# Gate and up of sixteen experts: the tokens' high and low parts as one 512-column operand

## The chip, the cores and the metric

One core of a Trainium2 chip runs the whole program. The metric is the device time of one execution in microseconds, lower is better. TensorE is called PE, VectorE DVE, ScalarE ACT, GpSimd POOL and SyncE SP, as the profile does.

## The reference

A hybrid layer (gated linear attention and RWKV-7), then a layer with a short convolution, then an expert-choice feed-forward over 2048 tokens of width 1024. Only the last part is touched:

```
aff = softmax(h @ w_router)                    # 2048 tokens, 16 experts
g, idx = top_k(transpose(aff), 256)            # each expert takes 256 tokens
xs  = h[idx]                                   # 16 x 256 x 1024
hid = silu(xs @ w_gate) * (xs @ w_up)          # 16 x 256 x 1024
ys  = (hid @ w_down) * g
out = zeros.at[idx].add(ys)
```

Everything is float32.

## The kernel before

`experts` (line 2560 on) runs the sixteen experts one after the other. Each has twelve weight chunks of 128 x 2048: gate and up alternate in chunks 0 to 7 (256 hidden columns each), down is in 8 to 11. Since the products use fp32r, each operand is split in a high part and a low rest, and a product is three passes, low weight by high data, high by low, high by high (`passes`, lines 2618 to 2622, used for gate, up and down alike). ACT makes a chunk's high part (L2612), DVE subtracts it from the loaded chunk for the low part (L2616). Six split buffers of each kind and four load buffers rotate; SP issues a load as soon as the low part of the chunk four before it is done.

**PE.** Gate and up run over eight blocks of 128 hidden columns (f = 0 to 7), each with two halves (gate, up), each half 8 x 3 products of 256 tokens into the first half of a bank: bank `2*(f%2)` for gate, the next for up. So even and odd blocks have banks of their own, and block f waits until DVE has multiplied block f-2 (semaphore `hid`). Before block 4, PE makes the list of the next expert's tokens from one-hot marks (`made.multiply`, L2541). After block 7 it waits for the last multiplication, transposes the next expert's 256 gathered tokens into banks 0 to 3 (`turn_tokens`, L2629, 16 transposes, half h in banks 2h and 2h+1), and runs down: per f 4 x 3 products of 512 columns into banks 4 to 7.

**ACT** for each f, in program order: silu of gate's bank (L2781), the hidden block's high part (L2783), and behind every odd f the high parts of two chunks six ahead (L2612). Then the next tokens' high parts (L2771), and in the down stage four more chunks, each as PE frees a buffer.

**DVE** for each f, in program order: four one-hot marks for the next expert if f is below 4 (L2532), at f=4 the two short reductions of the list (L2547, L2548), the multiplication silu times up's bank (L2830), the hidden block's low part (L2832), and behind every odd f the low parts of two chunks. Then the next tokens' low parts (L2809), four chunks' low parts, and after down the scaled rows of y (L2853).

Experts 0 to 14 are a loop, the last is written out behind it. It has no marks, no list and no turn of tokens. POOL gathers the next tokens and scatters y.

Of the kernel before, what the change touches and what calls it, by code (L numbers as in the profile page):

```python
# [16 lines left out]
ALU = mybir.AluOpType  # L17
ACT = mybir.ActivationFunctionType
AX = mybir.AxisListType

P = 128
T = 2048
D = 1024
KD = D // P
# [65 lines left out]
def sb(nc, ctx, name, shape, dt=F32):  # L90
    return ctx.enter_context(nc.sbuf_tensor(f"{ctx.name}_{name}", shape, dt))
# [2468 lines left out]
def experts(nc, k, wg, wu, wd, aff, idx_all, gate_all, out):  # L2560
# [9 lines left out]
    F32R = mybir.dt.float32r  # L2570
    with Phase("ex") as ctx:
        s = semaphores(nc, ctx, ["row", "load0", "load1", "load2", "load3", "hi", "lo", "used", "turned", "x_hi", "x_lo", "gu", "silu",
                                 "hid", "hid_hi", "hid_lo", "y", "ys", "idx", "gates", "consts", "parts", "at", "now", "hot", "listed", "chosen", "gate", "first"])
        gathered = [ctx.enter_context(nc.semaphore(f"gathered{h}")) for h in range(2)]
        sent = [ctx.enter_context(nc.semaphore(f"sent{h}")) for h in range(2)]
        mark = sb(nc, ctx, "mark", [P, 1])
# [1 line left out]
        w_hi = [sb(nc, ctx, f"w_hi{i}", [P, W], F32R) for i in range(SPLIT)]  # L2578
        w_lo = [sb(nc, ctx, f"w_lo{i}", [P, W], F32R) for i in range(SPLIT)]
        xg = sb(nc, ctx, "x_gathered", [P, 2, D])  # L2580
        x_hi = sb(nc, ctx, "x_hi", [P, KD, CAP], F32R)
        x_lo = sb(nc, ctx, "x_lo", [P, KD, CAP], F32R)
        h_hi = sb(nc, ctx, "hid_hi", [P, KD, CAP], F32R)
        h_lo = sb(nc, ctx, "hid_lo", [P, KD, CAP], F32R)
        sl = sb(nc, ctx, "silu", [P, 2, CAP])
        hid = sb(nc, ctx, "hidden", [P, 2, CAP])
        ys = sb(nc, ctx, "y", [P, 2, D])
        g2 = sb(nc, ctx, "g2_row", [P, D])
        idx = sb(nc, ctx, "idx", [P, 2, 2], U32)
# [28 lines left out]
        def passes(psum, lh, ll, rh, rl, first, last):  # L2618

            nc.tensor.matmul(psum, ll, rh, start=first, stop=False)  # L2620
            nc.tensor.matmul(psum, lh, rl, start=False, stop=False)  # L2621
            return nc.tensor.matmul(psum, lh, rh, start=False, stop=last)  # L2622

        def turn_tokens(pe):
            for h in range(2):
                for b in range(2):
                    for j in range(4):
                        kb = 4 * b + j
                        mm = nc.tensor.transpose(bank[2 * h + b][:, j * P:(j + 1) * P], xg[:, h, kb * P:(kb + 1) * P], k.ident[:])  # L2629
                    mm.then_inc(s["turned"], 1)  # L2630
# [36 lines left out]
        with nc.Block() as block:  # L2667
# [50 lines left out]
            @block.tensor  # L2718
            def _(pe):
                for h in range(2):  # L2720
                    pe.wait_ge(gathered[h], 16)
                turn_tokens(pe)

                def turn(e, last):
                    pe.wait_ge(s["x_lo"], e * 4 + 4)
                    for f in range(KD):
                        q = f // 2
                        if f == 4 and not last:
                            pe.wait_ge(s["ys"], e * 2 + 1)
                            made.multiply(pe, e + 1)  # L2730
                        if f >= 2:
                            pe.wait_ge(s["hid"], e * KD + f - 1)
                        for half in range(2):
                            c = 2 * q + half
                            if f % 2 == 0:
                                pe.wait_ge(s["lo"], e * CH + c + 1)
                            for kb in range(KD):
                                o = kb * 256 + (f % 2) * P
                                mm = passes(bank[2 * (f % 2) + half][:, 0:CAP], w_hi[c % SPLIT][:, o:o + P], w_lo[c % SPLIT][:, o:o + P],
                                            x_hi[:, kb, :], x_lo[:, kb, :], kb == 0, kb == KD - 1)  # L2740
                            mm.then_inc(s["gu"], 1)
                    if not last:

                        pe.wait_ge(s["hid"], e * KD + KD)
                        for h in range(2):
                            pe.wait_ge(gathered[h], e * 16 + 32)
                        turn_tokens(pe)
                    pe.wait_ge(s["ys"], e * 2 + 1)
                    if not last:
                        pe.wait_ge(s["gate"], e + 2)  # L2750
                    for f in range(KD):
                        c = 8 + f // 2
                        pe.wait_ge(s["hid_lo"], e * KD + f + 1)
                        if f % 2 == 0:
                            pe.wait_ge(s["lo"], e * CH + c + 1)
                        for h in range(2):
                            hs = slice(h * P, (h + 1) * P)
                            for b in range(2):
                                o = (f % 2) * D + b * 512
                                mm = passes(bank[4 + 2 * h + b][:], h_hi[:, f, hs], h_lo[:, f, hs], w_hi[c % SPLIT][:, o:o + 512],  # L2760
                                            w_lo[c % SPLIT][:, o:o + 512], f == 0, f == KD - 1)
                        if f % 2:
                            mm.then_inc(s["y"], 1)
                with pe.Fori(0, NE - 1) as e:
                    turn(e, False)
                turn(NE - 1, True)

            @block.scalar
            def _(act):
                def keep(n, at, src):  # L2770
                    nc.scalar.activation(x_hi[at], src, ACT.Copy).then_inc(s["x_hi"], 1)  # L2771

                def first(n, at, src):
                    act.wait_ge(s["turned"], n + 1)
                    keep(n, at, src)
                each_turned(first)

                def turn(e, last):
                    for f in range(KD):
                        act.wait_ge(s["gu"], e * 2 * KD + 2 * f + 1)  # L2780
                        nc.scalar.activation(sl[:, f % 2, :], bank[2 * (f % 2)][:, 0:CAP], ACT.Silu).then_inc(s["silu"], 1)  # L2781
                        act.wait_ge(s["hid"], e * KD + f + 1)
                        nc.scalar.activation(h_hi[:, f, :], hid[:, f % 2, :], ACT.Copy).then_inc(s["hid_hi"], 1)  # L2783
                        if f % 2:
                            for c in (f - 1, f):
                                if last and c + SPLIT >= CH:
                                    continue

                                act.wait_ge(s["gu"], e * 2 * KD + 2 * f + 2)
                                wrap = (e + 1, c + SPLIT - CH) if c + SPLIT >= CH else (e, c + SPLIT)  # L2790
                                split_hi(act, *wrap)
                    if not last:
                        def following(n, at, src):
                            act.wait_ge(s["turned"], e * 4 + 5 + n)
                            keep(n, at, src)
                        each_turned(following)
                        for d in range(4):
                            act.wait_ge(s["y"], e * 4 + d + 1)
                            split_hi(act, e + 1, 2 + d)
                with act.Fori(0, NE - 1) as e:  # L2800
                    turn(e, False)
                turn(NE - 1, True)

            @block.vector
            def _(dve):
# [13 lines left out]
                def turn(e, last):  # L2819
                    for f in range(KD):  # L2820
                        if not last and f < 4:
                            if f == 0:
                                made.begin(dve, e + 1)
                            for n in range(4):
                                made.mark(dve, 4 * f + n)
                        if not last and f == 4:
                            made.keep(dve, e + 1)
                        dve.wait_ge(s["gu"], e * 2 * KD + 2 * f + 2)
                        dve.wait_ge(s["silu"], e * KD + f + 1)  # L2829
                        nc.vector.tensor_tensor(hid[:, f % 2, :], sl[:, f % 2, :], bank[2 * (f % 2) + 1][:, 0:CAP], ALU.mult).then_inc(s["hid"], 1)  # L2830
                        dve.wait_ge(s["hid_hi"], e * KD + f + 1)
                        nc.vector.tensor_tensor(h_lo[:, f, :], hid[:, f % 2, :], h_hi[:, f, :].bitcast(F32), ALU.subtract).then_inc(s["hid_lo"], 1)  # L2832
                        if f % 2:
                            for c in (f - 1, f):
                                if last and c + SPLIT >= CH:
                                    continue
                                wrap = (e + 1, c + SPLIT - CH) if c + SPLIT >= CH else (e, c + SPLIT)
                                split_lo(dve, *wrap)
# [142 lines left out]
```

## Time and profile before

| | |
|---|---|
| median of 3 runs | 3572.96 us (3571.43 to 3576.19) |
| profiled execution, span from first to last instruction | 3570.0 us |
| profiled execution's own time | not given; the median of the runs is 2.96 us above its span |
| mean granted TensorE clock | 0.973 |
| PE, DVE, ACT, POOL busy | 94%, 54%, 38%, 16% of the span |
| first product of the experts | 2409.3 us into the span |

A line of the timeline gives an instruction's start, its duration, engine, source line, operation, output and inputs, the shapes, how many neighbours were merged, and in brackets the engine's idle time before it with what ended it. Matmuls are pipelined and their ends are modelled, so the distance between starts is what a product costs.

### The profile page before, as it was taken

To read this page: it belongs to the slowest core of one execution; us is meant where nothing else is said; L and a number is where in the kernel's file an instruction comes from. 1 tells how busy PE (TensorE), PEld (TensorE's weight loads), DVE (VectorE), ACT (ScalarE), POOL (GpSimd) and SP (SyncE) were. 2 spreads that over 40 slices of the span, in tenths; PEclk is the share of its full clock that TensorE was granted. 3 is DMA by queue.
4 is the path that set the end of the run, shared out by engine and by line. 5 is a ranking of instruction groups with operands and counts; after the bars stand their busy time and mean duration, and the time that the engine had idled before them with its cause. 6 is when DMAs were issued, how large, how long until landed. Compare 5 with 4: busy or idle time off the path is not lost. (4 is left out here: it accounts for less than half of the span.)

```text
span 3570.0 us, 75034 instructions
## 1 busy us (share of the span) xinstructions
PE 3353.1 (94%) x31456; PEld 2882.7 (81%) x31456; DVE 1936.9 (54%) x3309; ACT 1366.7 (38%) x1927; POOL 560.6 (16%) x792
## 2 busy tenths in 40 slices
PE   7999999999799998989999989929999999999997
PEld 5788888787577877878888878829999999999997
DVE  4666667666544655652122146575655565556553
ACT  5445454444256664320000013314444444444442
POOL 3455555555000000000000000000000100010001
PEclk9999999999899999999999999959999999999999
DMA  4221212211234434421111144335666666666662
GB/s 142 55 82 56 84 54 62 82 50 38 82 119 142 142 107 142 135 65 40 48 29 46 48 143 154 135 127 182 205 207 211 200 204 208 211 199 202 210 209 74
DMA packets 361076, 439.96 MB, mean 123 GB/s; under 512 B 15093, under 2 KB 300053, under 8 KB 359957
## 3 DMA queue, kind: packets, MB, share of 16 engines
q1 hardware_dynamic: 351640, 403.19, 34.5%
q0 software_dynamic: 9216, 33.56, 4.0%
q8 instruction: 172, 2.82, 0.3%
q14 instruction: 48, 0.39, 0.0%
HBM read 369.58 MB, written 67.13 MB: 122 GB/s over the span
## 5 line engine op out<-in xcount | busy, mean ns | idle before, releaser
L2620 PE MATMUL bank<-ex_x_hi,ex_w_lo 128*128 128x256 f32 x2048 | 581.7, 284 | 3.6 <-DVE ex_x_lo L2809 3.6
L2621 PE MATMUL bank<-ex_x_lo,ex_w_hi 128*128 128x256 f32 x2048 | 580.4, 283 | 0.0
L2622 PE MATMUL bank<-ex_x_hi,ex_w_hi 128*128 128x256 f32 x2048 | 580.2, 283 | 0.0
L2616 DVE TENSOR_TENSOR ex_w_lo<-ex_w_loaded,ex_w_hi 128x2048 fp32r<-128x2048 f32 x190 | 429.5, 2289 | 239.9 <-ACT ex_w_hi L2612 235.5
L2612 ACT ACTIVATE ex_w_hi<-ex_w_loaded 128x2048 fp32r<-128x2048 f32 x192 | 359.7, 1905 | 226.6 <-PE bank L2622 183.9
L2620 PEld LDWEIGHTS bank<-ex_x_hi,ex_w_lo 128*128 128x128 f32 x2048 | 393.8, 192 | 4.6 <-issue 4.0
L2621 PEld LDWEIGHTS bank<-ex_x_lo,ex_w_hi 128*128 128x128 f32 x2048 | 393.9, 192 | 0.6
L2622 PEld LDWEIGHTS bank<-ex_x_hi,ex_w_hi 128*128 128x128 f32 x2048 | 393.9, 192 | 0.0
L2688 POOL CAST ex_idx<-moe_idx_all 128x2 uint32 (+1 forms) x16 | 3.0, 186 | 1802.2 <-POOLq L79 1487.0
L264 PE MATMUL bank<-columns_columns_hi,weights_weights_lo 128*128 128x512 f32 x544 | 226.8, 417 | 9.4 <-DVE columns_columns_lo L848 4.4
L266 PE MATMUL bank<-columns_columns_hi,weights_weights_hi 128*128 128x512 f32 x544 | 214.1, 394 | 0.0
L265 PE MATMUL bank<-columns_columns_lo,weights_weights_hi 128*128 128x512 f32 x544 | 213.7, 393 | 0.0
L2783 ACT ACTIVATE ex_hid_hi<-ex_hidden 128x256 fp32r<-128x256 f32 x128 | 53.4, 417 | 415.3 <-DVE ex_hidden L2830 415.3
L759 ACT ACTIVATE rw_E<-bank 128x256 f32<-128x256 f32 x160 | 61.0, 381 | 378.4 <-PE bank L371 378.4
L2620 PE MATMUL bank<-ex_w_hi,ex_hid_lo 128*128 128x512 f32 x512 | 200.6, 392 | 0.0
L2622 PE MATMUL bank<-ex_w_hi,ex_hid_hi 128*128 128x512 f32 x512 | 199.4, 389 | 0.0
L2621 PE MATMUL bank<-ex_w_lo,ex_hid_hi 128*128 128x512 f32 x512 | 199.3, 389 | 0.0
L2290 PE MATMUL bank<-hidden_hT_split,sc_w_hi 128*128 128x512 f32 x512 | 199.2, 389 | 0.0
L1149 POOL TENSOR_TENSOR weights_weights_lo<-plain_weights,weights_weights_hi 128x1024 fp32r<-128x1024 f32 x67 | 164.2, 2450 | 207.6 <-ACT weights_weights_hi L613 207.5
L2289 PE MATMUL bank<-sc_x_hi,sc_w_lo 128*128 128x512 f32 x384 | 149.4, 389 | 0.0
L2291 PE MATMUL bank<-sc_x_hi,sc_w_hi 128*128 128x512 f32 x384 | 149.4, 389 | 0.0
L2830 DVE TENSOR_TENSOR ex_hidden<-ex_silu,bank 128x256 f32<-128x256 f32 x128 | 53.4, 417 | 166.4 <-PE bank L2622 166.4
(458 smaller groups left out, 8266.0 us busy)
## 6 DMA issues: line engine op xcount, KB each, us to landing
ex_w_loaded<-in_wg SPq DMA_DIRECT2D x64, 1024.0 KB, 5.4
ex_w_loaded<-in_wu SPq DMA_DIRECT2D x64, 1024.0 KB, 6.4
ex_w_loaded<-in_wd SPq DMA_DIRECT2D x64, 1024.0 KB, 5.1
plain_weights<-in_w_in SPq DMA_DIRECT2D x70, 512.0 KB, 4.6
gl_ada_tile<-in_ada_w SPq DMA_DIRECT2D x48, 512.0 KB, 4.2
plain_columns<-hT_dram SPq DMA_DIRECT2D x14, 1024.0 KB, 7.4
sc_w_loaded<-in_sc_w_in SPq DMA_DIRECT2D x23, 512.0 KB, 6.5
plain_columns<-in_x SPq DMA_DIRECT2D x16, 512.0 KB, 5.8
```

The source lines that it names most:

```text
L264: nc.tensor.matmul(psum, lo[:, kb, :], h_hi[:, :, at], start=(kb == 0), stop=False)
L265: nc.tensor.matmul(psum, hi[:, kb, :], h_lo[:, :, at], start=False, stop=False)
L266: mm = nc.tensor.matmul(psum, hi[:, kb, :], h_hi[:, :, at], start=False, stop=(kb == KD - 1))
L1149: nc.gpsimd.tensor_tensor(w_lo[n % 3], wraw[n % 3], w_hi[n % 3].bitcast(F32), ALU.subtract).then_inc(s["w_lo"], 1)
L2289: nc.tensor.matmul(psum, w_lo[i][:, kb, :], x, start=(kb == 0), stop=False)
L2290: nc.tensor.matmul(psum, w_hi[i][:, kb, :], hT[:, kb, of(q)], start=False, stop=False)
L2291: mm = nc.tensor.matmul(psum, w_hi[i][:, kb, :], x, start=False, stop=(kb == KD - 1))
L2612: nc.scalar.activation(w_hi[c % SPLIT][:], raw[:, c % LOADED, :], ACT.Copy).then_inc(s["hi"], 1)
L2616: nc.vector.tensor_tensor(w_lo[c % SPLIT][:], raw[:, c % LOADED, :], w_hi[c % SPLIT][:].bitcast(F32), ALU.subtract).then_inc(s["lo"], 1)
L2620: nc.tensor.matmul(psum, ll, rh, start=first, stop=False)
L2621: nc.tensor.matmul(psum, lh, rl, start=False, stop=False)
L2622: return nc.tensor.matmul(psum, lh, rh, start=False, stop=last)
```

## The change

In gate and up the tokens' high and low parts lie side by side, 256 columns each, in one tensor. The high weights then multiply both in one product of 512 columns, which fills the bank, and the low weights multiply the high tokens into the bank's first half. A half-block has 16 products in place of 24. The bank's halves have to be added: ACT copies the second half to SBUF, DVE adds the first half to it. ACT takes silu of that sum, and DVE multiplies with the sum of up. Besides, the wait ahead of the transposes is split: half 0 (banks 0 and 1) waits for the multiplication of f=6, half 1 for that of f=7.

```diff
-        x_hi = sb(nc, ctx, "x_hi", [P, KD, CAP], F32R)
-        x_lo = sb(nc, ctx, "x_lo", [P, KD, CAP], F32R)
+        x_both = sb(nc, ctx, "x_hi_and_lo", [P, KD, 2, CAP], F32R)
+        x_hi, x_lo = x_both[:, :, 0, :], x_both[:, :, 1, :]
...
+        sums = sb(nc, ctx, "gate_and_up", [P, 2, 2, CAP])
...
-        def turn_tokens(pe):
+        def two_sums(psum, lh, ll, r_both, rh, first, last):
+
+            nc.tensor.matmul(psum, lh, r_both, start=first, stop=False)
+            return nc.tensor.matmul(psum[:, 0:CAP], ll, rh, start=False, stop=last)
+
+        def turn_tokens(pe, ready=None):
             for h in range(2):
+                if ready is not None:
+                    pe.wait_ge(s["hid"], ready + h)
                 for b in range(2):
...
-                                mm = passes(bank[2 * (f % 2) + half][:, 0:CAP], w_hi[c % SPLIT][:, o:o + P], w_lo[c % SPLIT][:, o:o + P],
-                                            x_hi[:, kb, :], x_lo[:, kb, :], kb == 0, kb == KD - 1)
+                                mm = two_sums(bank[2 * (f % 2) + half], w_hi[c % SPLIT][:, o:o + P], w_lo[c % SPLIT][:, o:o + P],
+                                              x_both[:, kb, :, :].rearrange("p a t -> p (a t)"), x_hi[:, kb, :], kb == 0, kb == KD - 1)
                             mm.then_inc(s["gu"], 1)
                     if not last:
 
-                        pe.wait_ge(s["hid"], e * KD + KD)
                         for h in range(2):
                             pe.wait_ge(gathered[h], e * 16 + 32)
-                        turn_tokens(pe)
+                        turn_tokens(pe, e * KD + KD - 1)
...
                         act.wait_ge(s["gu"], e * 2 * KD + 2 * f + 1)
-                        nc.scalar.activation(sl[:, f % 2, :], bank[2 * (f % 2)][:, 0:CAP], ACT.Silu).then_inc(s["silu"], 1)
+                        nc.scalar.activation(sums[:, f % 2, 0, :], bank[2 * (f % 2)][:, CAP:2 * CAP], ACT.Copy).then_inc(s["of_lo"], 1)
+                        act.wait_ge(s["summed"], e * 2 * KD + 2 * f + 1)
+                        nc.scalar.activation(sl[:, f % 2, :], sums[:, f % 2, 0, :], ACT.Silu).then_inc(s["silu"], 1)
+                        act.wait_ge(s["gu"], e * 2 * KD + 2 * f + 2)
+                        nc.scalar.activation(sums[:, f % 2, 1, :], bank[2 * (f % 2) + 1][:, CAP:2 * CAP], ACT.Copy).then_inc(s["of_lo"], 1)
                         act.wait_ge(s["hid"], e * KD + f + 1)
...
-                        dve.wait_ge(s["gu"], e * 2 * KD + 2 * f + 2)
+                        for half in range(2):
+                            at = sums[:, f % 2, half, :]
+                            dve.wait_ge(s["of_lo"], e * 2 * KD + 2 * f + half + 1)
+                            nc.vector.tensor_tensor(at, at, bank[2 * (f % 2) + half][:, 0:CAP], ALU.add).then_inc(s["summed"], 1)
+                        dve.wait_ge(s["summed"], e * 2 * KD + 2 * f + 2)
                         dve.wait_ge(s["silu"], e * KD + f + 1)
-                        nc.vector.tensor_tensor(hid[:, f % 2, :], sl[:, f % 2, :], bank[2 * (f % 2) + 1][:, 0:CAP], ALU.mult).then_inc(s["hid"], 1)
+                        nc.vector.tensor_tensor(hid[:, f % 2, :], sl[:, f % 2, :], sums[:, f % 2, 1, :], ALU.mult).then_inc(s["hid"], 1)
```

The two new semaphores, `of_lo` and `summed`, join the list of names.

## Rows read from the trace of the kernel before

**Rows 1.** Busy time, one expert's period: us, PE, PEld, DVE, ACT, POOL, clock, DMA

```profile
2983.12:3054.61 71.49, 70.70 (x529) 66.69 (x528) 42.29 (x57) 31.16 (x33) 6.14 (x8) 1.00 0.64 205
```

**Rows 2.** Chain of waits, 2987 to 3060 us, by line

```profile
by line: PE bank L2621 31.8%; PE bank L2620 31.8%; PE bank L2622 31.6%; PE bank L2629 2.7%; PE bank L2541 1.1%; DVE ex_hidden L2830 0.6%; issue 0.4%; DVEq L2829 0.1%
```

**Rows 3.** Timeline of PE: start, us, line, operands

```profile
2983.12 0.28 PE L2620 MATMUL bank<-ex_x_hi,ex_w_lo 128*128 128x256 f32 x1
...
3006.15 0.96 PE L2541 MATMUL bank<-ex_parts_now,ex_one_hot 128*128 128x5 bf16 x32
...
3042.82 0.39 PE L2622 MATMUL bank<-ex_w_hi,ex_hid_hi 128*128 128x512 f32 x1
...
3054.38 0.39 PE L2622 MATMUL bank<-ex_w_hi,ex_hid_hi 128*128 128x512 f32 x1
...
3055.08 0.28 PE L2621 MATMUL bank<-ex_x_lo,ex_w_hi 128*128 128x256 f32 x1
...
3061.92 0.28 PE L2621 MATMUL bank<-ex_x_lo,ex_w_hi 128*128 128x256 f32 x1
```

**Rows 4.** Timeline of DVE, same expert, 2987 to 3014 us

```profile
2987.85 2.73 DVE L2853 SCALAR_TENSOR_TENSOR ex_y<-bank,ex_gates,ex_g_row 128x512 f32<-128x512 f32 x4 [0.21 <-DVE ex_gates L2846]
...
2990.57 0.19 DVE L2528 COPY ex_parts_now<-ex_token_parts 128x80 bf16 x1
2990.79 0.88 DVE L2532 TENSOR_SCALAR ex_one_hot<-ex_one_to,ex_place_now 128x256 bf16<-128x256 bf16 x4
2991.58 0.41 DVE L2830 TENSOR_TENSOR ex_hidden<-ex_silu,bank 128x256 f32<-128x256 f32 x1
2992.48 0.43 DVE L2832 TENSOR_TENSOR ex_hid_lo<-ex_hidden,ex_hid_hi 128x256 fp32r<-128x256 f32 x1 [0.48 <-ACT ex_hid_hi L2783]
2992.82 0.87 DVE L2532 TENSOR_SCALAR ex_one_hot<-ex_one_to,ex_place_now 128x256 bf16<-128x256 bf16 x4
2994.92 0.42 DVE L2830 TENSOR_TENSOR ex_hidden<-ex_silu,bank 128x256 f32<-128x256 f32 x1 [1.23 <-PE bank L2622]
...
3002.04 0.87 DVE L2532 TENSOR_SCALAR ex_one_hot<-ex_one_to,ex_place_now 128x256 bf16<-128x256 bf16 x4
3002.82 0.41 DVE L2830 TENSOR_TENSOR ex_hidden<-ex_silu,bank 128x256 f32<-128x256 f32 x1
...
3013.56 0.15 DVE L2547 TENSOR_REDUCE moe_idx_all<-bank 128x4 f32 x1
...
3013.70 0.41 DVE L2830 TENSOR_TENSOR ex_hidden<-ex_silu,bank 128x256 f32<-128x256 f32 x1
```

**Rows 5.** Timeline of ACT, same expert, block 0 into block 1

```profile
2992.03 0.42 ACT L2783 ACTIVATE ex_hid_hi<-ex_hidden 128x256 fp32r<-128x256 f32 x1 [5.10 <-DVE ex_hidden L2830]
2992.35 0.37 ACT L2781 ACTIVATE ex_silu<-bank 128x256 f32<-128x256 f32 x1
```

**Rows 6.** Timeline, all engines, end of gate and up

```profile
3030.36 0.42 DVE L2830 TENSOR_TENSOR ex_hidden<-ex_silu,bank 128x256 f32<-128x256 f32 x1 [3.07 <-PE bank L2622]
...
3031.02 1.94 PE L2629 MATMUL bank<-moe_ident,ex_x_gathered 128*128 128x128 f32 x16 [0.79 <-DVE ex_hidden L2830]
...
3032.72 0.48 PE L2620 MATMUL bank<-ex_w_hi,ex_hid_lo 128*128 128x512 f32 x1
```

**Rows 7.** Timeline of DVE, first expert, its first and last multiplication

```profile
2417.36 0.42 DVE L2830 TENSOR_TENSOR ex_hidden<-ex_silu,bank 128x256 f32<-128x256 f32 x1 [7.13 <-PE bank L2622]
...
2458.54 0.42 DVE L2830 TENSOR_TENSOR ex_hidden<-ex_silu,bank 128x256 f32<-128x256 f32 x1 [3.08 <-PE bank L2622]
```

**Rows 8.** Busy time of two earlier stretches, columns as rows 1

```profile
1143.00:1152.00 9.00, 6.66 (x36) 6.03 (x36) 6.97 (x7) 8.96 (x11) 0.00 (x0) 0.81 1.00 280
978.00:986.00 8.00, 5.26 (x24) 4.08 (x23) 4.93 (x6) 6.90 (x9) 0.00 (x0) 1.00 0.09 35
```

**Rows 9.** Waits of PE in those stretches: us in total, times, longest

```profile
PE bank L1334 <- DVE columns_columns_lo L1691: 2.3, 1, 2.3
PE bank L1310 <- DVE gl_q_in L1751: 2.7, 1, 2.7
```

More of the change, by code:

```diff
@@ L2572, in experts @@
         s = semaphores(nc, ctx, ["row", "load0", "load1", "load2", "load3", "hi", "lo", "used", "turned", "x_hi", "x_lo", "gu", "silu",
-                                 "hid", "hid_hi", "hid_lo", "y", "ys", "idx", "gates", "consts", "parts", "at", "now", "hot", "listed", "chosen", "gate", "first"])
+                                 "of_lo", "summed", "hid", "hid_hi", "hid_lo", "y", "ys", "idx", "gates", "consts", "parts", "at", "now", "hot", "listed", "chosen", "gate", "first"])
         gathered = [ctx.enter_context(nc.semaphore(f"gathered{h}")) for h in range(2)]
```

## The prediction

> **What bounds the kernel now.** I read the stretch of the experts first, one expert at a time: from the first gate product of one to that of the next lie 71.49 us, TensorE (PE) is busy for 70.70 of them, VectorE (DVE) for 42.29, ScalarE (ACT) for 31.16, at the full granted clock [rows 1]. The chain of waits over the same expert says that the busy share is the limit: some 95% of it is the three product lines L2620 to L2622 [rows 2]. So the matmuls decide, and the other engines have room, on average. The timelines then give the spacing of the products [rows 3] and the places where DVE and ACT stand beside them [rows 4, 5]; the end of an expert's gate and up, where PE waits for the last hidden block, is in [rows 6].
>
> Read there that DVE works in program order, as ACT does: in an even column block f it writes four one-hot marks (f below 4), multiplies, and subtracts; in an odd one the two large splits follow. The product of f=2 at about 3002.8 comes right behind the splits of f=1 and the marks, with no wait for PE: here DVE is already the later one [rows 4].
>
> **What the products give.** 51 spacings of 512 columns between 3042.82 and 3054.38 are 226.7 ns each; 57 of 256 columns between 3055.08 and 3061.92 are 120.0 ns [rows 3]. The 256 more columns cost 106.7 ns, 2.4 columns per ns, so each product has 13.3 ns besides its columns. Three products of 256 (360 ns) become one of 512 and one of 256 (346.7 ns): the columns stay, one fixed part goes. 16 experts x 16 half-blocks x 8 = 2048 groups x 13.3 ns = 27.3 us of PE, 1.71 us per expert. No row shows a group of mixed widths: it lies between 320 ns, its columns alone, and 360, if nothing is saved; I take the sum of the two spacings.
> The Trainium skill (TensorE: Matmul & The Clock Gate, Back-to-back issue gap) has a warm spacing of N/2.4 + 2.5 ns; by that 2048 x 2.5 ns = 5.1 us would go, an estimate. The trace disagrees, at 120.0 and 226.7 ns against 109 and 216.
>
> **What is added behind them.** Both halves of a bank must be added before silu, and before the multiplication. ACT copies the second half out, DVE adds, ACT takes silu, ACT copies the up block's second half, DVE adds, DVE multiplies. Where DVE comes late already, the time from DVE being free to the start of the multiplication, which was nothing, becomes a chain X, priced by nearest rows:
> - gate's addition (same shape as the multiplication, 0.41 us) to silu's start: 0.45 us, as from the multiplication at 2991.58 to ACT at 2992.03 [rows 4, 5].
> - silu to the next copy on ACT: 0.32 us between starts, as from 2992.03 to 2992.35 [rows 5]; at most silu's own 0.37.
> - the copy of up's half to its addition: 0.37 us for reading a bank, as silu did [rows 5], and some 0.05 for the hand-over, 0.42; bounds 0.40 and, by the subtraction that starts 0.45 after the hidden block's copy [rows 4, 5], 0.45.
> - up's addition to the multiplication, both on DVE with a semaphore between: 0.41 plus a hand-over. It is 0.03 behind the copy of 0.19 us at 2990.57 (marks start at 2990.79), but 0.21 before the rows of y, where two more waits stand behind the first [rows 4]. Here one more wait (silu) does: I take 0.12, so 0.53; bounds 0.44 and 0.63.
>
> X = 0.45 + 0.32 + 0.42 + 0.53 = 1.72 us; bounds 1.61 and 1.91.
> The Trainium skill (VectorE: DVE Perf Modes, The DRAIN you can't avoid) says that a semaphore between two vector operations costs nothing extra; by that X would be 1.60, an estimate, and the sum below 13 us lower. The 0.21 us before y speak against it.
>
> The copy of gate's half costs nothing: ACT can issue it behind the hidden copy, 0.32 after it, so it ends about 1.2 us behind the multiplication, and DVE comes free after 1.24. Its cover is DVE's subtraction; where marks follow it has 0.79 us more. A table load for silu, once per expert, falls into f=0, where ACT stood idle for 5.10 us until DVE came [rows 5]. The loads on SP wait for the splits' low parts, which come up to 3 us later; each is issued a pair of blocks or more (13 us) before its chunk is split, so I cost this at nothing. Behind ACT's new wait for the addition stand its other copies and the large splits, behind DVE's waits the low parts; both delays are in the chain below, since DVE's low parts wait for ACT's high ones in the odd blocks' 7.12 us.
>
> **DVE's chain in one expert.** From rows of before [rows 4]: marks to the multiplication 0.79 (2990.79 to 2991.58), four times, 3.16; the two short reductions at f=4, 0.14; from the multiplication to the next block's first work 1.24 in even blocks (2991.58 to 2992.82), four times, 4.96; in odd ones with two splits 7.12 (2994.92 to 3002.04), three times, 21.36. Sum 29.62, and with 8 X = 13.76: 43.38 us to the start of f=7's multiplication. DVE starts 7.67 us behind PE's first product (2990.79 against 2983.12 [rows 3, 4]), since the rows of y come first. So the last multiplication starts 51.05 us after the first product; before it was 47.24 (3030.36), set by PE [rows 6].
>
> PE meanwhile does f=0 to 3 in 4 x 16 x 346.7 ns = 22.2 us, then wants the place list, whose last four marks DVE begins at 7.67 + 11.97 + 3 X = 24.8 (11.97 being the steps above up to there) and ends 0.9 later; with the second half of the list (half of 0.96 us [rows 3]) block 4 starts at about 26.2, and four blocks end at 48.4. A result is seen some 0.3 later, and copy and addition take 0.42 + 0.53 = 0.95 more, so PE would allow the multiplication at 49.6. DVE is last, by 1.4 us.
>
> Behind it: from the multiplication to the transposes 0.66, 16 transposes until the down products 1.70 (3030.36, 3031.02, 3032.72 [rows 6]). With the split wait the first eight transposes run early, so 0.66 + 0.85 = 1.51 instead of 2.36. Down and its end don't change, 21.89 us (3032.72 to the next expert's first product, 3054.61). Period: 51.05 + 1.51 + 21.89 = 74.45 us, 2.96 more than 71.49.
>
> **Sum.** Expert 0 has no rows of y ahead: its first multiplication (2417.36 [rows 7]) waits for PE and comes 0.95 later, then 28.83 + 7 X = 40.87 go to its last one, 2459.2 where it was 2458.54: +0.6. Then 14 periods x 2.96 = 41.4; the fifteenth turn of tokens -0.85; the last expert has no marks, and there PE is last again: -1.7. Together +39.5 us. The profiled span is 3570.0, so 3609.5; the median of the runs is 2.96 above that span, and I add as much: **3612.5 us**. About 0.2% (7 us) is what a measurement can tell from no change.
>
> X counts 8 x 14 = 112 times: its bounds move the sum by -12 and +21 us, 3600 to 3634. The bounds of the mixed group change nothing: at 360 ns PE's four last blocks end 0.85 us later, inside the 1.4 by which DVE is late; at 320 nothing waits for what PE gains.
>
> **Rivals.**
> - *PE stays the bound, faster.* If the additions cost less than X = 1.15 us per block, less than two additions and a hand-over, DVE is done before PE: the last multiplication starts at 47.24 - 1.71 + 0.95 = 46.48, the period is 69.88, 1.61 shorter; 15 x 1.61 + 1.7 = 26 us less, 3547. For it: DVE is busy for only 42.29 of 71.49 us. Against it: that room lies in the down stage, not in gate and up. It breaks even at X = 1.35. Chance 0.12.
> - *Near break-even*, X about 1.35, or an order of ACT and DVE that hides part of a hand-over: 3573, 3560 to 3585. Chance 0.08.
> - *The clock falls too.* PE idles some 3.5 us at the place list, between small products, and about 2.1 us between the two groups of transposes (the first, behind f=6's multiplication at 48.09, ends at 48.09 + 0.66 + 0.85 = 49.6; the second starts at 51.71). Idle PE of 2.3 us at 1145 brought a stretch of 9 us to a mean of 0.81; 2.7 us near 980 left 8 us at 1.00 [rows 8, 9]. A mean of 0.81 over 9 us is 3.4 us at the lower level, 1.2 in place of 2.4 GHz, so 1.7 us of work lost; 14 times 24 us, 3636. Before, the turn of tokens and the place list passed at full clock [rows 1]. Chance 0.23.
> - *The change doesn't shorten the group* (360 ns as before): PE would then allow the last multiplication at 50.5, still ahead of DVE's 51.05. The result is the forecast's, so it has no chance of its own.
>
> **How the numbers follow.** The forecast, DVE's chain with the clock held, has 0.57; its own range is 3600 to 3634. Slower by over 0.2%: 0.57 + 0.23 and a part of the break-even case, 0.81. Same: 0.05. Faster: 0.12 and 0.02. The range leaves out the faster rival (0.12) and the top of the clock's case: 3574 to 3642.
>
> **What would show it.** In the profile after: products in groups of 346.7 ns; an addition group of 256 instructions near 0.41 us; 8 multiplications per expert with no wait for PE ahead of nearly any; PE waiting for the marks after f=3 and for the hidden block between two groups of eight transposes; a period near 74.5 us between first gate products, and a DVE chain of 43.4 us. I am wrong if the period is under 71.49, if DVE's multiplications still wait for PE, or if X measures under 1.35.

## The result and the profile after

The changed kernel takes 3625.82 us (median of 4 runs, 3624.99 to 3628.88) against 3573.21 before: 1.0149 times as long, 95% interval 1.0137 to 1.0161. The profiled span went from 3570.0 to 3623.3 us, 53.3 more.

The page of the kernel after, its first part (busy time, share of the span, instructions) and the costliest groups that are new:

```profile
span 3623.3 us, 71645 instructions
...
PE 3368.7 (93%) x29408; PEld 2793.5 (77%) x29408; DVE 2038.7 (56%) x3565; ACT 1472.6 (41%) x2198; POOL 557.1 (15%) x792
...
L2842 DVE TENSOR_TENSOR ex_gate_and_up<-ex_gate_and_up,bank 128x256 f32<-128x256 f32 x256 | 106.9, 418 | 118.7 <-ACT ex_gate_and_up L2792 113.9
```

PE has 2048 products fewer and DVE 256 additions of 418 ns more. The idle time ahead of the additions, 113.9 us of it until ACT's copy of up's half (L2792), is a wait that the kernel before didn't have. The same expert as in [rows 1], from its first product to the next expert's, and below it the stretch from the place list into block 4 (columns as in [rows 1]):

```profile
3011.07:3086.35 75.28, 72.01 (x402) 61.28 (x400) 48.64 (x73) 37.84 (x50) 5.92 (x8) 0.98 0.62 195
3036.50:3043.50 7.00, 6.96 (x46) 5.94 (x47) 4.26 (x8) 4.98 (x6) 0.00 (x0) 0.76 0.09 36
```

The period is 75.28 us in place of 71.49, PE waits for over 3 of them, and the granted clock, which stood at 1.00, falls to a mean of 0.76 over 7 us. Waits of PE in this period (us in total, times, longest):

```profile
PE bank L2541 <- DVE ex_one_hot L2532: 2.1, 1, 2.1
PE bank L2637 <- DVE ex_hidden L2845: 1.1, 1, 1.1
```

Both are waits for DVE: for the marks of block 3 and for the last hidden block. DVE's timeline of that expert (start, duration, idle time before it in brackets), blocks 0 and 1, block 5, and the last multiplication; it answers to [rows 4]:

```profile
3018.75 0.87 DVE L2532 TENSOR_SCALAR ex_one_hot<-ex_one_to,ex_place_now 128x256 bf16<-128x256 bf16 x4
3019.54 0.41 DVE L2842 TENSOR_TENSOR ex_gate_and_up<-ex_gate_and_up,bank 128x256 f32<-128x256 f32 x1
3020.71 0.42 DVE L2842 TENSOR_TENSOR ex_gate_and_up<-ex_gate_and_up,bank 128x256 f32<-128x256 f32 x1 [0.75 <-ACT ex_gate_and_up L2792]
3021.26 0.43 DVE L2845 TENSOR_TENSOR ex_hidden<-ex_silu,ex_gate_and_up 128x256 f32<-128x256 f32 x1
...
3025.02 0.42 DVE L2845 TENSOR_TENSOR ex_hidden<-ex_silu,ex_gate_and_up 128x256 f32<-128x256 f32 x1
...
3047.36 0.43 DVE L2845 TENSOR_TENSOR ex_hidden<-ex_silu,ex_gate_and_up 128x256 f32<-128x256 f32 x1
...
3048.62 0.41 DVE L2842 TENSOR_TENSOR ex_gate_and_up<-ex_gate_and_up,bank 128x256 f32<-128x256 f32 x1
3050.79 0.42 DVE L2842 TENSOR_TENSOR ex_gate_and_up<-ex_gate_and_up,bank 128x256 f32<-128x256 f32 x1 [1.76 <-ACT ex_gate_and_up L2792]
3051.33 0.43 DVE L2845 TENSOR_TENSOR ex_hidden<-ex_silu,ex_gate_and_up 128x256 f32<-128x256 f32 x1
...
3063.14 0.43 DVE L2845 TENSOR_TENSOR ex_hidden<-ex_silu,ex_gate_and_up 128x256 f32<-128x256 f32 x1
```

X can be read off directly, from gate's addition to the multiplication: 3019.54 to 3021.26, 1.72 us. X's steps are 0.45 us from gate's addition to silu (3019.54 to 3019.99), 0.32 to ACT's copy of up's half, 0.40 to up's addition and 0.55 to the multiplication. ACT's side of them:

```profile
3019.99 0.42 ACT L2790 ACTIVATE ex_silu<-ex_gate_and_up 128x256 f32<-128x256 f32 x1 [3.80 <-DVE ex_gate_and_up L2842]
3020.31 0.36 ACT L2792 ACTIVATE ex_gate_and_up<-bank 128x256 f32<-128x256 f32 x1
```

Neither addition nor multiplication of block 0 waits for PE. Only in block 5 does the second addition wait longer, 1.76 in place of 0.75 us. Setting the starts of the multiplications against the first product (3011.07), with the prediction's own sums:

| block | 0 | 1 | 4 | 5 | 7 |
|---|---|---|---|---|---|
| predicted, us | 10.18 | 13.93 | 36.29 | 39.25 | 51.05 |
| measured, us | 10.19 | 13.95 | 36.29 | 40.26 | 52.07 |

The forecast chain holds to 0.02 us up to block 4 and loses 1.0 in block 5. PE's timeline shows why, at the place list and behind it (L2541 is the list, L2627 and L2628 the long and the short product), then the turn of tokens:

```profile
3033.68 0.46 PE L2541 MATMUL bank<-ex_parts_now,ex_one_hot 128*128 128x5 bf16 x12
3036.23 1.17 PE L2541 MATMUL bank<-ex_parts_now,ex_one_hot 128*128 128x5 bf16 x20 [2.10 <-DVE ex_one_hot L2532]
3037.26 0.47 PE L2627 MATMUL bank<-ex_x_hi_and_lo,ex_w_hi 128*128 128x512 f32 x1
...
3038.79 0.63 PE L2627 MATMUL bank<-ex_x_hi_and_lo,ex_w_hi 128*128 128x512 f32 x1
3039.22 0.41 PE L2628 MATMUL bank<-ex_x_hi_and_lo,ex_w_lo 128*128 128x256 f32 x1
3039.43 0.63 PE L2627 MATMUL bank<-ex_x_hi_and_lo,ex_w_hi 128*128 128x512 f32 x1
...
3041.70 0.39 PE L2627 MATMUL bank<-ex_x_hi_and_lo,ex_w_hi 128*128 128x512 f32 x1
3041.93 0.28 PE L2628 MATMUL bank<-ex_x_hi_and_lo,ex_w_lo 128*128 128x256 f32 x1
3042.04 0.40 PE L2627 MATMUL bank<-ex_x_hi_and_lo,ex_w_hi 128*128 128x512 f32 x1
...
3061.47 1.03 PE L2637 MATMUL bank<-moe_ident,ex_x_gathered 128*128 128x128 f32 x8
3063.62 1.09 PE L2637 MATMUL bank<-moe_ident,ex_x_gathered 128*128 128x128 f32 x8 [1.11 <-DVE ex_hidden L2845]
3064.47 0.48 PE L2621 MATMUL bank<-ex_w_hi,ex_hid_lo 128*128 128x512 f32 x1
```

After 3.6 us with little but small products, a group of two products takes 640 ns (3038.79 to 3039.43), and some 350 again from 3041.70 on: the lower level of the clock, in one stretch in each of experts 1 to 14. By the mean of 0.76 over 7 us it costs PE 1.7 us of work. Up's product of block 5 ends late; By the prediction's own sums PE was 0.7 us ahead of DVE there (its product seen at 26.2 + 32 x 0.3467 + 0.3 = 37.6, DVE ready for the copy at 39.25 - 0.95 = 38.3), so the other 1.0 us reaches the end. From the last multiplication to down it is now 1.33 us (3063.14 to 3064.47), 2.36 in [rows 6].

### The profile page after: what moved, and what is told of

It reads as the page before. It is cut to its first block and busy times, and to the rows that moved or that the text cites. A ratio compares the mean times of both kernels' runs of the same rounds, so it can differ in the third digit from the quotient of the medians.

```text
span 3623.3 us, 71645 instructions
## 1 busy us (share of the span) xinstructions
PE 3368.7 (93%) x29408; PEld 2793.5 (77%) x29408; DVE 2038.7 (56%) x3565; ACT 1472.6 (41%) x2198; POOL 557.1 (15%) x792
## 3 DMA queue, kind: packets, MB, share of 16 engines
q1 hardware_dynamic: 351640, 403.19, 34.5%
## 5 line engine op out<-in xcount | busy, mean ns | idle before, releaser
L2627 PE MATMUL bank<-ex_x_hi_and_lo,ex_w_hi 128*128 128x512 f32 x2048 | 746.1, 407 | 3.9 <-DVE ex_x_hi_and_lo L2820 3.9
L2628 PE MATMUL bank<-ex_x_hi_and_lo,ex_w_lo 128*128 128x256 f32 x2048 | 585.4, 286 | 0.0
L2627 PEld LDWEIGHTS bank<-ex_x_hi_and_lo,ex_w_hi 128*128 128x128 f32 x2048 | 396.5, 194 | 100.9 <-issue 4.3
L2628 PEld LDWEIGHTS bank<-ex_x_hi_and_lo,ex_w_lo 128*128 128x128 f32 x2048 | 398.9, 195 | 0.6
L2842 DVE TENSOR_TENSOR ex_gate_and_up<-ex_gate_and_up,bank 128x256 f32<-128x256 f32 x256 | 106.9, 418 | 118.7 <-ACT ex_gate_and_up L2792 113.9
L2790 ACT ACTIVATE ex_silu<-ex_gate_and_up 128x256 f32<-128x256 f32 x128 | 53.5, 418 | 264.8 <-DVE ex_gate_and_up L2842 263.1
L2242 ACT ACTIVATE sc_w_hi<-sc_w_loaded 128x1024 fp32r<-128x1024 f32 x16 | 16.8, 1058 | 286.4 <-PE bank L2291 286.4
L264 PEld LDWEIGHTS bank<-columns_columns_hi,weights_weights_lo 128*128 128x128 f32 x544 | 102.9, 189 | 33.6 <-issue 6.2
```

The lines of the kernel that those rows point to most:

```text
L264: nc.tensor.matmul(psum, lo[:, kb, :], h_hi[:, :, at], start=(kb == 0), stop=False)
L2627: nc.tensor.matmul(psum, lh, r_both, start=first, stop=False)
L2628: return nc.tensor.matmul(psum[:, 0:CAP], ll, rh, start=False, stop=last)
L2842: nc.vector.tensor_tensor(at, at, bank[2 * (f % 2) + half][:, 0:CAP], ALU.add).then_inc(s["summed"], 1)
```

## The experiments

All medians stand beside the kernel before on the same chip, 3573 us; ratios are of those runs. The theory is that in gate and up the chain of ACT and DVE (X, 1.72 us per block) ends last, so that what PE gains is hardly seen, and that the clock adds what the chain alone does not explain. There are three rivals: the products are not shorter; the added work costs by itself, wherever it lies; the lost time is PE's. Edits are shown in short.

**Each half of the change alone.** First the changed kernel without the additions (it leaves out the addition of the banks' second halves, and the copies):

```diff
-    act: copy, wait summed, silu(sums), wait gu, copy
+    act: silu(bank[2 * (f % 2)][:, 0:CAP])
-    dve: two additions; hid = sl * sums
+    dve: hid = sl * bank[2 * (f % 2) + 1][:, 0:CAP]
```

> Leaves out the additions: silu and the multiplication read the banks' first halves again, so the product of high weights and low tokens is computed and not used. My theory (the products got shorter, VectorE's chain of additions eats more than they give): PE sets the end again, the last multiplication starts at 47.24 - 1.71 = 45.5 us after the first product, the period is 45.5 + 1.33 + 21.88 = 68.7 us against 71.48, the run 3531 us (14 x 2.75 + 2.5 + 1.7 less than 3573). Rival (a group of 512 and 256 columns is not shorter than three of 256): only the split wait is left, period 70.4, 3558 us. By the Trainium skill's fixed part of 2.5 ns: 3553 us.

Measured: 3538.35 us, 0.9901 (0.9885 to 0.9918), period 69.24. It has the split wait too. Then the kernel before with only the wait ahead of the transposes split:

```diff
-                        pe.wait_ge(s["hid"], e * KD + KD)
-                        turn_tokens(pe)
+                        turn_tokens(pe, e * KD + KD - 1)
```

> The kernel before with the split wait ahead of the transposes alone, three products and no additions. My theory: the eight transposes of half 0 leave the path, 1.03 us per expert as the profile after shows (2.36 to 1.33 us from the last multiplication to down), 15 times: 3557.5 us, period 70.45. Rival (the transposes' time was hidden behind the wait for the gathered tokens or comes back in down): 3573 us.

Measured: 3558.61 us, 0.9956 (0.9939 to 0.9972), period 70.49. One expert of each, the first without additions (columns as in [rows 1]):

```profile
2893.50:2962.74 69.24, 69.24 (x401) 59.56 (x400) 42.21 (x57) 31.17 (x33) 6.13 (x8) 1.00 0.66 212
2833.73:2904.22 70.49, 70.49 (x529) 66.69 (x528) 42.22 (x57) 31.16 (x33) 6.14 (x8) 1.00 0.66 208
```

So the split wait is worth 1.0 us per expert, and the products another 1.25, not 1.71. The distance between long products of the run without additions, in blocks 0 to 3 and 4 to 7:

```profile
2894.19 0.40 PE L2627 MATMUL bank<-ex_x_hi_and_lo,ex_w_hi 128*128 128x512 f32 x1
...
2898.43 0.40 PE L2627 MATMUL bank<-ex_x_hi_and_lo,ex_w_hi 128*128 128x512 f32 x1
...
2917.36 0.40 PE L2627 MATMUL bank<-ex_x_hi_and_lo,ex_w_hi 128*128 128x512 f32 x1
...
2938.86 0.40 PE L2627 MATMUL bank<-ex_x_hi_and_lo,ex_w_hi 128*128 128x512 f32 x1
```

12 groups lie in the first pair, 353.3 ns each, 62 in the second, 346.8. The forecast's 346.7 holds here only behind the place list; 64 x 6.7 + 64 x 13.2 ns give 1.27 us. That PE gains is shown, and the rival of no gain falls. The 2.5 ns that the Trainium skill gives besides the columns for a single warm product (TensorE: Matmul & The Clock Gate, Back-to-back issue gap) would make it 5.1 us in all, an estimate; the trace disagrees, as the two runs above lie 20.3 us apart.

**The order alone.** The changed kernel, with the same instructions, ACT's two copies ahead of silu:

```diff
-    copy(gate); wait summed; silu; wait gu; copy(up)
+    copy(gate); wait gu; copy(up); wait summed; silu
```

> The changed kernel with ScalarE's two copies ahead of silu, nothing else moved, so silu and up's addition run side by side and X falls from 1.72 to about 0.9 us. My theory (X decides, threshold 1.35 for break-even, 1.15 for PE): PE sets the end again, last multiplication at about 47.1, period 47.1 + 1.33 + 21.88 = 70.3 us, run 3555 us. Rival (the loss is the added work itself, 256 additions and 256 copies, or PE's lower clock, not the order of the hand-overs): the work is the same, 3610 to 3626 us.

Measured: 3559.80 us, 0.9961 (0.9947 to 0.9975), 66 us less than the changed kernel with as many instructions on each engine. Its DVE, block 0 of one expert:

```profile
2912.59 0.75 DVE L2842 TENSOR_TENSOR ex_gate_and_up<-ex_gate_and_up,bank 128x256 f32<-128x256 f32 x2
2913.49 0.43 DVE L2845 TENSOR_TENSOR ex_hidden<-ex_silu,ex_gate_and_up 128x256 f32<-128x256 f32 x1 [0.15 <-ACT ex_silu L2792]
```

X is 0.90 us: up's addition runs while ACT takes silu. (In blocks 1, 5 and 7 the second addition waits longer, for a copy that waits for PE.) The period is 70.5 to 70.9, and the clock holds in experts 1 to 14. Of the 87 us that the additions cost (3625.82 against 3538.35), 66 were the order of the hand-overs with the lower clock that came with it; 21 are left.

**The place list later.** The changed kernel with `made.multiply` on PE and `made.keep` on DVE at block 5 in place of 4:

```diff
-                        if f == 4 and not last:
+                        if f == 5 and not last:
...
-                        if not last and f == 4:
+                        if not last and f == 5:
```

> The changed kernel with the place list made ahead of block 5 in place of block 4, on PE and VectorE. My theory for the 0.85 to 1.0 us by which f=5's multiplication is later than my chain says: PE idles at the list until the marks of f=3 are written, the granted clock falls, block 4 and 5 run slower and up's product of f=5 comes late. With the list one block later PE waits 2 us there instead of 4, the clock holds, f=5's multiplication starts at 39.25 and the last at 51.05, period 74.26, run 3613 us. Rival (block 5 is late for another reason, an engine's order or a load): 3626 us.

Measured: 3624.95 us, 1.014 (1.0123 to 1.0156), by the total a miss: it is the rival's number. The trace shows that both are half right. In experts 1 to 14 block 5 multiplies 39.25 us and block 7 51.05 us after the first product, as the chain without the clock has it. But the clock now falls at the turn of tokens, in every second expert. Busy time of that stretch in two experts in sequence:

```profile
2608.00:2616.00 8.00, 5.83 (x29) 4.82 (x28) 4.54 (x8) 5.38 (x8) 0.00 (x0) 0.79 0.58 193
2683.00:2691.00 8.00, 5.62 (x35) 4.55 (x34) 3.89 (x9) 5.17 (x9) 0.00 (x0) 1.00 0.70 231
```

The periods alternate between 74.25 and 75.8 us. PE waited 1.87 us between the two groups of transposes in both. So with the clock at 1.00 block 5 is not late; the place where the clock falls moved, and the sum stayed.

**PE's gain taken away, the additions kept.** In seven of the eight groups of a half-block the long product is two of 256 columns:

```diff
-            nc.tensor.matmul(psum, lh, r_both, start=first, stop=False)
+            if first: nc.tensor.matmul(psum, lh, r_both, start=True, stop=False)
+            else: two products of 256 columns, one into each half of the bank
```

> The changed kernel with its additions, but in seven of the eight groups of a half-block the 512-column product is two of 256 again, so PE gets none of what the change gives there (three products of 120 ns, 360 ns a group). My theory (the chain of VectorE and ScalarE ends gate and up, PE's time does not): only block 5's product, which is already last by 0.85 to 1.0 us where the clock falls, comes some 0.3 us later; period 75.5 us, run 3626 to 3632 us. Rival (PE's own time still counts in full): what the products gave, 1.25 us per expert as the run without additions shows, is added, 3645 us.

Measured: 3629.71 us, 1.0158 (1.0141 to 1.0174), 4 us more than the changed kernel, with intervals that overlap. By the spacings above the long products of those groups save PE 0.75 to 1.1 us per expert, 12 to 18 us in all, so most of what they give is unseen there.

**One more instruction on DVE, in both kernels.** An addition of 128x256 whose result nobody reads, ahead of DVE's wait in each block. The kernel before writes it to a spare tile, as below; the changed kernel writes it to the hidden block, which the multiplication then overwrites:

```diff
+                        nc.vector.tensor_tensor(spare, g2[:, 0:CAP], g2[:, CAP:2 * CAP], ALU.add)
```

> The changed kernel with one more addition of 128x256 on VectorE per block, ahead of gate's addition, on data that nobody needs. My theory (VectorE is last in gate and up): some 0.33 us per block, 8 in the chain of an expert, 2.6 us less the up to 1.0 that block 5 waits for its product anyway: period 77 to 77.8 us, run 3648 to 3662 us. Rival (PE or its clock is last): 3626 us.

> The same additional instruction in the kernel before, ahead of VectorE's wait for the product. My theory (VectorE has room for it there, since it waits for PE in five of eight blocks): nothing, 3573 us, period 71.48. Rival (busy time on VectorE costs wherever it is): 15 x 2.6 = 40 us more, 3613 us.

Measured: in the changed kernel 3667.33 us, 1.0264 (1.0243 to 1.0284), 41.5 us more, and above the range that I gave; in the kernel before 3572.64, 1.0001 (0.999 to 1.0011). In the kernel before the trace shows where it goes (L2829 is the extra addition):

```profile
3003.27 0.42 DVE L2829 TENSOR_TENSOR ex_spare<-ex_g_row 128x256 f32<-128x256 f32 x1
3003.61 0.42 DVE L2832 TENSOR_TENSOR ex_hidden<-ex_silu,bank 128x256 f32<-128x256 f32 x1
...
3005.64 0.42 DVE L2829 TENSOR_TENSOR ex_spare<-ex_g_row 128x256 f32<-128x256 f32 x1
3006.88 0.42 DVE L2832 TENSOR_TENSOR ex_hidden<-ex_silu,bank 128x256 f32<-128x256 f32 x1 [0.83 <-PE bank L2623]
```

Block 2's multiplication moves back by 0.33 us; block 3's only waits less for PE, 0.83 us where it was 1.51. In the changed kernel nothing takes it up: in experts 1 to 14 the multiplication of block 0 starts 10.52 us behind the first product in place of 10.18, and that of block 7, where the clock leaves it alone, 53.74 in place of the chain's 51.05. That is 2.69 us in an expert, 38 in fourteen. Expert 0 is 3.6 us longer besides, with two more stretches at the lower clock; the experts begin 1.9 us later, which is within what the runs differ by there. The lower clock takes about as much from experts 1 to 14 as before.

**What is left on the path, removed.** Both copies first and the list later together:

> Both copies ahead of silu, and the place list one block later. My theory (with X near 0.9, PE is last again but for 0.45 us at the place list, where it waits for the marks of block 3): that wait goes, period 70.1 to 70.5 against 70.5 to 70.9, run 3553 us. Rival (a clock that falls at the turn of tokens, as with the list later and X at 1.72): up to 1.5 us in every second expert, 3562 to 3570 us.

Measured: 3552.96 us, 0.9942 (0.9925 to 0.9958), period 70.18, the clock at 1.00 in each of experts 1 to 14. Then also the transposes behind down's first block in place of ahead of it, so that PE waits for no hidden block, and the same move, split wait included, in the kernel before with its three products:

```diff
                     for f in range(KD):
+                        if f == 1 and not last:
+                            for h in range(2): pe.wait_ge(gathered[h], e * 16 + 32)
+                            turn_tokens(pe, e * KD + KD - 1)
                         c = 8 + f // 2
```

> Copies ahead of silu, list one block later, and the 16 transposes behind down's first block in place of ahead of it, so that PE waits for no hidden block at the end of gate and up (what is left of the additions on the path, about 0.9 us per expert). My theory: down starts right behind the last product at about 45.7 us, period 45.7 + 21.9 + 1.75 for the transposes = 69.3 us against 70.18, run 3540 us, faster than the kernel before and than the split wait alone. Rival (the transposes cost more inside down, or VectorE's low parts of the tokens now come too late for the splits behind them): 3553 us or more.

> The kernel before with its three products, the transposes behind down's first block and nothing else. My theory: there only 0.66 us of waiting stood ahead of the transposes, of which the split wait took most; the last product starts at 46.84, period 46.96 + 21.9 + 1.75 = 70.6 us, run 3559 us, no better than the split wait alone. So what the longer products are worth with the additions hidden is the distance of the run above to this one, 19 us. Rival: both gain alike, and the distance is under 7 us.

Measured: 3541.86 us, 0.991 (0.9894 to 0.9927), and 3559.24, 0.9961 (0.9946 to 0.9975). One expert of each:

```profile
2832.71:2902.05 69.34, 69.34 (x401) 59.57 (x400) 48.17 (x73) 38.01 (x50) 6.15 (x8) 1.00 0.67 212
2836.11:2906.62 70.51, 70.51 (x530) 66.64 (x528) 42.20 (x57) 31.15 (x33) 6.13 (x8) 1.00 0.66 208
```

PE is busy for the whole period in both, 69.34 and 70.51 us. With the additions hidden, the longer products are worth 17.4 us, and the first of these versions is faster than both kernels, 0.9% under the kernel before.

## Why the prediction was right, and where not

- *The products.* Forecast 13.3 ns per group, 1.71 us per expert. Measured, in the run without additions, 6.7 ns in blocks 0 to 3 and 13.2 in blocks 4 to 7, 1.25 us per expert. The term was too large; as foreseen, little of it was seen while DVE was last.
- *X.* Forecast 1.72 (1.61 to 1.91), measured 1.72. The part with the widest bounds, from one vector operation to the next on the same engine, was put at 0.53 and is 0.54 to 0.55 (3020.71 to 3021.26). The step before it, put at 0.42, is 0.40 (3020.31 to 3020.71): that the sum fits to 0.01 us is luck, its steps fit to 0.02. In the Trainium skill (VectorE: DVE Perf Modes, The DRAIN you can't avoid) a semaphore between vector copies costs nothing extra; with that the last step would be the operation's 0.42 alone, and the trace disagrees. ACT loads its tables twice per expert in place of once (1.28 us each, at 3013.21 and 3014.90), which the forecast did not have; silu of block 0 still waits 3.80 us behind them, so it costs nothing.
- *DVE's chain.* Right to 0.02 us through block 4. That it ends the stage is shown twice over, by the extra instruction (41.5 us in one kernel, none in the other) and by the two copies in another order (66 us).
- *The clock.* Here the likeliest case failed: it said that the clock holds. The rival did happen together with the chain, in each of experts 1 to 14. Of the two places that it names it was the place list, and only 0.85 to 1.0 us lay on the path; in expert 1 the lower level lasted longer and cost 1.95. The rival's 1.7 us per expert counted the whole loss. The forecast put this term at nothing, and it is 14 us, as much as the 13 between 3612.5 and the result. That the result still lies within 3600 to 3634 is luck: those bounds are X's, X came out in their midst, and no term of that range was the clock's.
- *The turn of tokens.* 1.33 us where 1.51 was forecast: 0.18 x 15 = 2.7 us better. From the multiplication to the transposes it is 0.48 us (3063.14 to 3063.62), not 0.66; the 0.85 of eight transposes holds.
- *The first and the last expert.* Expert 0's last multiplication comes 1.95 us later where +0.6 was forecast: the sum let DVE's chain run from block 0 on, but in block 1 the second addition still waits 2.35 us, for a copy that waits for PE, so that block takes 5.53 us in place of 3.75; the first multiplication comes 0.5 earlier than forecast. The last expert's products end 0.83 earlier for -1.7. It has no place list, and its groups keep 353.3 ns to the end: 128 x 6.7 ns are the 0.86 that its products give.

Together: 39.5 + 13 x 0.92 + 1.95 - 2.7 + 1.35 + 0.9 = 53.0, against 53.3 measured.

## What to carry to other kernels

A stage can be bound by an engine that is busy for two thirds of it (here DVE, 34.5 of the 52.5 us up to the last multiplication), when its instructions take turns with those of a third engine: add up the path in program order, hand-overs included, from the point where the engine comes free. If it binds, change the order before the work: letting ScalarE copy ahead of its wait took 0.82 us off X, which an expert has eight times, while the shorter products give 1.25 us in a whole expert. And measure a gain on PE with the new tail removed and with it hidden, or a useful product shape looks like a bad one.

## What was not expected of the hardware

- Products of 512 and 256 columns in turn have two steady spacings, 353.3 and 346.7 ns per pair at full clock, in the same kernel with the same operands. Without the additions 353.3 holds up to the place list and 346.7 behind it, in each of experts 1 to 14; with the list a block later (the version of 3541.86 us) 353.3 holds for five blocks, and 80 x 6.7 + 48 x 13.2 ns are its 1.17 us per expert. In the changed kernel, where PE waits at the list, either can follow: 353.5 in expert 8 (23 groups, 3052.99 to 3061.12), 346.7 in expert 9 (3128.05 to 3136.03). The six experts with the longer one are those in which block 5 is 1.0 us late, not 0.85. What sets it was not tested. At the lower level of the clock a pair takes 640 ns, 768 columns at 1.2 per ns: nothing is left there besides the columns.
- The same wait of 1.87 us between the two groups of transposes was followed by a lower clock in one expert and by none in the next, in turn.
- On DVE a wait for its own last result costs more with each further wait between: 0.03 us with none [rows 4], 0.12 to 0.13 with one (up's addition to the multiplication), 0.21 with two (the gates to the rows of y). These are three cases, not a law.
